# Sparse attention of a two-block layer: keys and values in the heads' own width, two heads at a time, last selection between the first steps

### Which function is being tuned?

```python
def dsa_branch(q, c_kv, q_idx, k_idx, w_idx, w_uk, w_uv, rel_bias):
    q_lat = jnp.einsum('bshd,hcd->bshc', q, w_uk)
    def block(args):                                  # one block of 128 queries
        dots = jnp.einsum('bqhd,bsd->bqhs', qi, k_idx)
        score = jnp.einsum('bqh,bqhs->bqs', wi, jax.nn.relu(dots))
        score = jnp.where(causal[None], score, -jnp.inf)
        _, idx = lax.top_k(score, topk)               # 128 keys per query
        ...
        logits = jnp.einsum('bqhc,bqkc->bqhk', ql, c_sel) * ATT_SCALE + bias
        probs = jax.nn.softmax(logits, axis=-1)
        return jnp.einsum('bqhk,bqkc->bqhc', probs, c_sel)
    o = jnp.einsum('bshc,hcd->bshd', o_lat, w_uv)
```

### What was edited?

1. Keys and values are brought to the heads' width before the attention. `wuk` is turned (`uturn`, L1121 after the change), four products 128x512 make `kh` (two heads each, in the upper and lower 64 rows), four make `v_tok` (all heads by 128 tokens each). `qlat`, `ckv_tok`, `olat` and the products with `wuv` behind the attention are gone.
2. The steps become 16 pair-steps `s`: pair `s // 4`, block `BLOCK_ORDER[s % 4]` = 0, 3, 2, 1. The two heads' logits are two matmuls 64 rows deep in the row halves, into two banks; their values two matmuls 64 columns wide in the column halves, into one bank, accumulated over the key blocks. The factors are 8 matmuls of 64 columns a pair, and DVE multiplies a pair's values by them once (`scale_pair`), between the two heads of the next pair's block 2. Values come two pair-steps later, transposes one.
3. The 16 rounds of `top8(1)` move from ahead of the attention to behind its first six half-steps: 2, 2, 3, 3, 3, 3.
4. `_rates` gives 3, 2, 3, 2, 3, 2 pieces to the first six half-steps, 2, 2, 2, 8 to the last four: 60 pieces in all, 52 are left to the recurrence.
5. At the end the load of `masks` waits for the last bias sum, and DVE makes the running sums (L2468 before) without first waiting for the last head's factors.

```diff
-_rates = [1 + (a % 5 == 4) for a in range(GAP2)] + [8]
+_rates = [3 - a % 2 for a in range(6)] + [1 + (a % 5 == 4) for a in range(6, GAP2 - 3)] + [2, 2, 2, 8]
@@ order of the uses of the three banks
-for _a in range(DSA_STEPS + 4):
-    if _a < DSA_STEPS:
-        _aux("logit", _a)
-    if 2 <= _a < DSA_STEPS + 2:
-        _aux("turn2", _a - 2)
-    if _a in YA_AT:
-        _aux("ya", YA_AT[_a])
+for _s in range(PAIR_STEPS + 2):
+    for _n in range(2):
+        if _s < PAIR_STEPS:
+            _aux("logit", 2 * _s + _n)
+    for _n in range(2):
+        if 1 <= _s <= PAIR_STEPS:
+            _aux("turn2", 2 * (_s - 1) + _n)
@@ PE, a pair-step
+            for s in range(PAIR_STEPS + 2):
+                if s < PAIR_STEPS:
+                    p, i = pair_step(s)
+                    end = (i + 1) * P
+                    banks = [aux_wait("logit", 2 * s + n) for n in range(2)]
+                    for n, dst in enumerate(banks):
+                        rows = slice(64 * n, 64 * n + 64)
+                        mm(dst[:, 0:end], qa[rows, p, i * P:end], kh[rows, p, 0:end], start=True,
+                           stop=True).then_inc(aux_ready, 1)
+                fill("proj2", FILL2[2 * s])
+                if s >= 2:
+                    pair_values(s - 2)
+                if 1 <= s <= PAIR_STEPS:
+                    for n in range(2):
+                        a = 2 * (s - 1) + n
+                        dst = aux_wait("turn2", a)
+                        pe.wait_ge(exp2_done, a + 1)
...
+                fill("proj2", FILL2[2 * s + 1])
@@ ACT, a pair-step (after the exponentials of both heads)
+                for t in closed(FILL2[2 * s]):
+                    keep_gate(t)
+                if s >= 5 and s % QB == 1:
...
+                    fn(rstd[:, :], stat_bank[:, :], ACT.Copy).then_inc(factors_kept, 1)
+                if 1 <= s <= PAIR_STEPS:
+                    n = (pair_step(s - 1)[1] + 1) * P
+                    for m in range(2):
+                        b = 2 * (s - 1) + m
+                        act.wait_ge(aux_ready, AUX["turn2", b] + 1)
+                        fn(attn2_t[:, m, 0:n], aux_bank("turn2", b)[:, 0:n], ACT.Copy).then_inc(
+                            aux_sem("turn2", b), 1)
@@ DVE, behind each half-step
-                for _r in range(TOPK // 16 if n >= TILES2.index("gate0") - 2 else 0):
-                    top8(1)
-            selected(1)
+            rounds = [2, 2, 3, 3, 3, 3]
...
+                    for _r in range(rounds[a] if a < len(rounds) else 0):
+                        top8(1)
+                    if a == len(rounds) - 1:
+                        selected(1)
```

More of the change, by code:

```diff
@@ new lines, in pair_values @@
+            def pair_values(s):
+                p, i = pair_step(s)
+                dst = tile_bank("dsa", p)
+                if s % QB == 0:
+                    wait_bank("dsa", p)
+                    wait(aux_read("vlat", DSA_PAIRS - 1))
+                if s % QB == QB - 1:
+                    pe.wait_ge(sums_inverted, p + 1)
+                    if p:
+                        pe.wait_ge(factors_kept, p)
+                    else:
+                        pe.wait_ge(rstd_ready, STAT["kidx"] + 1)
+                    for j in range(QB):
+                        for n in range(2):
+                            column = key_factors(p)[:, QB * n + j:QB * n + j + 1]
+                            step = mm(stat_bank[64 * n:64 * n + 64, j * P:(j + 1) * P],
+                                      column.broadcast_to([P, 64]), ident[:, :], start=True, stop=True)
+                    step.then_inc(factors_ready, 1)
+                for n in range(2):
+                    wait(aux_read("turn2", 2 * s + n))
+                for j in range(i + 1):
+                    for n in range(2):
+                        first = 64 * (2 * p + n)
+                        step = mm(dst[64 * n:64 * n + 64, i * P:(i + 1) * P], v_tok[:, j, first:first + 64],
+                                  attn2_t[:, n, j * P:(j + 1) * P], start=(j == 0), stop=(j == i))
+                if s % QB == QB - 1:
+                    step.then_inc(head_ready, 1)
@@ L2372, in take_tile2 @@
                 elif kind == "qa":
[L2373 to L2375 removed]
+                    dst = qa[:, t, :]
                 elif kind == "i":
@@ L2471, in make_sum, with scale_pair @@
                     sum_.then_inc(sums_ready, 1)
[L2474 to L2484 removed]
+            def scale_pair(p):
+                dve.wait_ge(factors_kept, p + 1)
+                dve.wait_ge(head_ready, HEADS + p + 1)
+                v.tensor_tensor(ya[:, p, :], tile_bank("dsa", p)[:, :], rstd[:, :], ALU.mult).then_inc(
+                    tile_sem("dsa", p), 1)
+                wait(tile_read("dsa", p))
+                dve.sem_inc(chunk_ready, 1)
+            rounds = [2, 2, 3, 3, 3, 3]
+            for s in range(PAIR_STEPS):
+                p, i = pair_step(s)
+                end = (i + 1) * P
+                for n in range(2):
+                    a = 2 * s + n
                     dve.wait_ge(bias_mask_ready, a + 1)
@@ new lines, in _ @@
+                    if n == 0 and s >= 6 and s % QB == 2:
+                        scale_pair((s - 6) // QB)
+            dve.wait_ge(exp2_done, DSA_STEPS)
+            dve.wait_ge(factors_ready, DSA_PAIRS - 2)
+            v.reciprocal(key_factors(DSA_PAIRS - 1), key_sums(DSA_PAIRS - 1)).then_inc(sums_inverted, 1)
+            make_forget(0)
+            make_forget(1)
+            make_keys(0)
+            step(v.memset(pair_d[:, :, :], 0.0))
+            dve.wait_ge(aux_ready, AUX["turn2", DSA_STEPS - 1] + 1)
@@ L2522, in make_qk @@
+            for n in range(3):
+                make_sum(0, n)
             def make_qk(h, l):
```

270 lines of the change are left out of this document (104 added, 166 removed).

### What did one profiled run look like?

The page is one execution under the profiler, slowest core; times in us unless marked ns, Lnnn a source line. Parts: engine busy times, 40 slices in busy tenths (PEclk is TensorE's granted clock), DMA queues, the critical chain, the costliest instruction groups (busy, mean ns, idle before and its releaser), DMA issues.

```text
span 1892.8 us, 23659 instructions
## 1 busy us (share of the span) xinstructions
PE 1821.3 (96%) x8356; PEld 1469.0 (78%) x8356; DVE 1089.7 (58%) x1658; ACT 665.9 (35%) x1010; POOL 207.6 (11%) x272
## 2 busy tenths in 40 slices
PE   6998999999999999999989998999898999999988
PEld 4676888888888888888866776789776888888866
DVE  6565588888334655542262677587666655552265
ACT  5333333333223222222243334565453322232244
POOL 2332000000000000000024454433000000000000
PEclk9999999999999999999999999999999999999999
DMA  4677232323222222232222233232341323233211
GB/s 157 61 84 45 89 111 100 100 90 117 94 87 89 89 100 100 90 117 92 83 87 69 95 126 134 73 108 77 117 143 57 102 98 100 92 119 106 83 61 73
DMA packets 55459, 180.61 MB, mean 95 GB/s; under 512 B 6336, under 2 KB 7104, under 8 KB 55392
## 3 DMA queue, kind: packets, MB, share of 16 engines
q1 hardware_dynamic: 43344, 157.33, 24.8%
q10 hardware_dynamic: 12048, 22.40, 7.6%
HBM read 167.65 MB, written 12.06 MB: 95 GB/s over the span
## 4 chain that ended last, share of the span: by engine, by line
PE 82%; DVE 10%; ACT 3%; DMA 2%; issue 2%; ACTq 0%; POOL 0%; SPq 0%; DVEq 0%
PE bank L801 20%; PE bank L802 20%; PE bank L803 20%; PE bank L823 3%; PE bank L825 2%; PE bank L824 2%; DVE score L2399 2%; PE bank L897 2%; PE bank L898 1%; PE bank L899 1%; DVE best L2398 1%; DMA raw<-in_w_proj 1%; PE bank L839 1%; PE bank L1148 1%; PE bank L1232 1%
## 5 line engine op out<-in xcount | busy, mean ns | idle before, releaser
L1341 ACT ACTIVATE w_hi<-raw 128x1024 fp32r<-128x1024 f32 (+2 forms) x281 | 305.0, 1089 | 737.1 <-PE bank L803 625.4
L801 PE MATMUL bank<-a_hi,w_hi 128*128 128x512 f32 x1192 | 467.0, 392 | 3.1 <-DVE gate L2383 2.1
L803 PE MATMUL bank<-a_hi,w_lo 128*128 128x512 f32 x1192 | 464.7, 390 | 0.0
L802 PE MATMUL bank<-a_lo,w_hi 128*128 128x512 f32 x1192 | 464.5, 390 | 0.0
L1957 DVE TENSOR_TENSOR w_lo<-raw,w_hi 128x1024 fp32r<-128x1024 f32 (+2 forms) x222 | 284.2, 1280 | 255.3 <-ACT w_hi L1341 242.0
L801 PEld LDWEIGHTS bank<-a_hi,w_hi 128*128 128x128 f32 x1192 | 224.2, 188 | 57.9 <-issue 7.7
L715 POOL TENSOR_TENSOR w_lo<-raw,w_hi 128x256 fp32r<-128x256 f32 x196 | 150.1, 798 | 1018.0 <-ACT w_hi L1341 1018.0
L803 PEld LDWEIGHTS bank<-a_hi,w_lo 128*128 128x128 f32 x1192 | 224.1, 188 | 47.4
L802 PEld LDWEIGHTS bank<-a_lo,w_hi 128*128 128x128 f32 x1192 | 224.1, 188 | 45.7
L801 PE MATMUL bank<-h_hi,w_hi 128*128 128x512 f32 x528 | 205.4, 389 | 0.0
L802 PE MATMUL bank<-h_lo,w_hi 128*128 128x512 f32 x528 | 205.4, 389 | 0.0
(11 more groups left out here) (330 smaller groups left out, 2315.5 us busy)
## 6 DMA issues: line engine op xcount, KB each, us to landing
raw<-in_w_up SPq DMA_DIRECT2D x132, 512.0 KB, 3.4
raw<-in_w_down SPq DMA_DIRECT2D x48, 704.0 KB, 4.0
raw<-in_w_proj SPq DMA_DIRECT2D x59, 512.0 KB, 3.5
raw<-in_w_wo SPq DMA_DIRECT2D x8, 512.0 KB, 3.6
raw<-in_w_branch SPq DMA_DIRECT2D x16, 256.0 KB, 2.7
gates_in<-spill ACTq DMA_DIRECT2D x16, 256.0 KB, 2.9
raw<-in_w_out SPq DMA_DIRECT2D x8, 512.0 KB, 3.9
raw<-in_w_ple SPq DMA_DIRECT2D x8, 512.0 KB, 3.4
```

What stands on the lines that cost most here:

```text
L801: mm(dst[:, :], wh, hi[:, k, :], start=(first and c == 0), stop=False)
L802: mm(dst[:, :], wh, lo[:, k, :], start=False, stop=False)
L803: step = mm(dst[:, :], wl, hi[:, k, :], start=False, stop=(last and c == n - 1))
L1341: fn(w_hi[:, slot, 0:size], raw[:, slot, 0:size], ACT.Copy).then_inc(unit_high, 1)
```

### How long did it take before?

| | us |
|---|---|
| median of 3 runs | 1894.69 (1892.78 to 1895.48) |
| time of the profiled execution | 1894.94 |
| its span, first to last instruction | 1892.8 |
| PE busy in the span | 1821.3 (96%) |
| DVE, ACT, POOL busy | 1089.7, 665.9, 207.6 |
| chain of work that ended last, share on PE, on DVE | 82%, 10% |
| first logits of the sparse attention, from the span's start | 1150.0 |

### Faster or slower?

| | before | after |
|---|---|---|
| median, us | 1894.64 (4 runs, 1892.78 to 1895.48) | 1911.65 (4 runs, 1909.58 to 1914.62) |
| profiled execution, us | 1894.94 | 1914.62 |
| its span | 1892.8 | 1912.8 |
| first logits, from the span's start | 1150.0 | 1153.7 |
| last exponential ends | 1231.55 | 1255.39 |

The changed kernel is 17.0 us slower by the medians, 19.7 by the two profiled executions. The forecast was 1905, 10.1 slower.

A forecast was written before the change was run, and what follows sets the result against it. PE bounded the old attention; the new one was to be held by engines waiting in a loop. Projection 0.6, attention 14.7, recurrence -7.2 and clock 2 sum to +10.1 on 1894.94: 1905 us, range 1899 to 1911.

The forecast's parts named there:

- Projection stage: PE behind the projection tiles: new products 2.80 us three times and 1.74 once, 0.6 us more in all.
- The first pair: Attention's beginning: DVE's late first sum and queued rounds delay PE; second pair starts 36.0 us after the first logits.
- The loop: Pair-steps wait on logits, DVE half-steps, second exponential and ACT's copy: 3.4, 6.2, 5.8, 4.1 us by block, 19.5 a pair.
- PE's own work for a pair: Attention: logits 3.0, transposes 2.2, values 2.8, factors 1.0 and 9.3 pieces 7.0, together 16.0 us.
- The last pair: Fourth pair to its block 1: 3.4 + 8.1 + 5.8 = 17.3 us, with one more `keep_gate` of 1.93.
- The clock: PE at 1.2 GHz behind idle times of the first pair, felt at the second pair's start: 2 us (0 to 4).
- The recurrence: After the attention, 52 pieces for 62: head 0 about 2.0 us back, heads 1 to 3 5.2; 7.2 us earlier.
- B: Rival: PE remains the bound behind the beginning, 16.0 against 19.5 us a pair; 1891 us (1889 to 1893), chance 0.13.
- C: Rival: the clock falls in the short stalls of every pair-step; +19 us, 1924 us, chance 0.10.
- D: Rival: column halves don't run beside each other for 128 columns; +6.6 us values, +3 factors, 1908 us, chance 0.07.
- The size of the saving: PE has about 15 us less to do, from logits, values, `ya` and factors, less 0.6 behind the projection tiles.

The follow-up runs named there:

- both edits: Changed kernel, each head's transposes copied on ACT right behind its own exponential, and the 16 rounds moved back ahead of the attention: 1882.24 us.

### Why the prediction came out as it did

**The mechanism was right in the main, its sum 7 us short.** Forecast +10.1, measured +17.0.

- *Projection stage*, forecast +0.6: the drains show +0.25. The 3.5 us beside it in the profiled execution belong to no step of the change.
- *The first pair*, forecast 36.0 us: 36.4 (1153.72 to 1190.11), with a stall of 6.82 where 7 was worked out and a first sum at +4.58 for +4.65. Block 2 started at +19.5, as forecast; the two steps behind it missed by +0.8 and -0.4, which in part cancel, so the end is nearer than the steps. That it rests on the queued rounds was shown by moving them back.
- *The loop*. Block 3: forecast 6.2, measured 6.22. Block 2: 5.8, measured 6.1. Block 1: 4.1, measured 4.75 and 4.2. Block 0: 3.4, measured 3.4 and 4.1. From block 3 to block 3: 19.5, measured 20.5. Blocks 3 and 2, where PE waits for ACT's copy, came out as the loop's terms say, within 0.3 (the order on ACT is the cause, and `keep_gate` with the factors is 7.4 us of it). **The step that failed is in blocks 1 and 0**: the prediction gave them the loop's length too, but PE did not wait there. Its own work was as long or longer, and it goes with the pieces: block 1 took 4.75 with three pieces and 4.20 with two, block 0 took 3.40 with two and 4.09 with three. PE's own work for a pair, taken at 16.0, was 16.9 and 17.3 (17.9 less 0.6 of waits) in the kernel with the copies between the exponentials. The longer of the two had to be taken step by step, and not once for the pair.
- *The last pair*: the fourth pair's start to its block 1, forecast 17.3, measured 19.1 (1232.69 to 1251.81). Block 0 is 0.7 of the difference, and the step from block 2 to block 1, at a clock of 0.76, is 1.0 (6.8 for 5.8).
- *The clock*, forecast 2 us: the two stretches at 0.72 and 0.76 stand at the second pair's start (5.63 us, where the same step at full clock took 4.09) and in the last pair's block 2 (6.83 for 6.09). That is 1.5 and 0.7, so 2.3.
- In sum the last exponential came 20.1 us later than before, counted from the first logits, for 14.7 and 2 forecast. **This is one half of the miss** (3.4 us): 0.3 is the clock, 0.4 the first pair, 0.9 the three later steps of block 2, 1.6 the steps in which PE's own work was the bound, and 0.2 the rest.
- *The recurrence*, forecast 7.2 us earlier, **is the other half**: 4.1. Head 0 was to give back 2.0 and gave 0.4. From the last exponential to DVE's first products it took 12.1 us (forecast 11.3, before 12.6). From there to head 1's first products it was 19.3 us, as before. This reading failed too: I read 1267.11 as head 1's first products. They are at 1263.41:

```profile
1263.41 0.83 DVE L2531 TENSOR_TENSOR qk<-hk,decay 128x256 f32<-128x256 f32 x1
```

  So head 0's stretch was 19.3 us before, and not 23.0. The weight split that it lost (two for three) saved no time, and the stretch now ended on a wait for another engine:

```profile
1286.80 0.78 DVE L2549 TENSOR_TENSOR qk<-hk,decay 128x256 f32<-128x256 f32 x1 [1.23 <-ACT decay L1789]
```

  Heads 1 to 3 with what follows gave 3.6 for 5.2 forecast: heads 2 and 3 gave 4.7, but head 1 took 21.5 us where it had taken 20.4, at a mean clock of 0.94 behind a stall of PE of 1.92 us.

**The rivals.** B (PE stays the bound) was not this kernel's case, but it is what the kernel becomes when the copies stand elsewhere; my 1891 for it was too high for a kernel with both edits and 3 us too low for one that keeps its rounds. C: the clock did not swing in the short stalls. Between 1196.0 and 1236.8, with stalls of 0.96 to 2.19 us before two of every four pairs of logits, it stayed at 1.00; it fell behind the stalls of 6.82, 3.54 and 3.65, and once, in the recurrence, behind one of 1.92. The Trainium skill ("TensorE: Matmul & The Clock Gate", section on psum-queue depth-cycling) tells of a kernel in which brief idle times between groups of matmuls made the clock swing; in this stretch the trace does not show that. It is not excluded for stalls of this length: in the kernel with `keep_gate` behind the copies the clock was 0.50 behind a stall of 2.20. D: two column halves of 128 columns do overlap, 0.26 us a pair for 0.38 in a row. By the rule that the prediction cites from the Trainium skill ("TensorE: Matmul & The Clock Gate", Part 3: weight loads overlap running matmuls only in other row groups), the order of the halves could make no difference; the runs show 3.8 us.

**The size of the saving** was right: 15 us less work for PE forecast, 15.1 found by busy time once nothing else held PE up. The kernel as a whole got 12.2 of it (12.6 with the old table of pieces); where the rest went was not traced.

### What carries over to other kernels?

When a change widens a step so that it uses more PSUM banks in one go than there are spare ones, write down for each bank which instruction frees it, and what stands ahead of that instruction on its engine; copies that free a bank belong ahead of work that nobody waits for, and between two instructions that wait for another engine. Work that is hidden in an idle stretch must not be queued behind the event that ends the stretch. And before a change is given up as slower, look whether any engine is busy throughout. Here none was, and two changes of order turned 17 us lost into 12 gained.

### What did the runs show of the hardware that was not expected?

- The same stall on PE, 2.50 and 2.51 us at the same place in two executions, was followed once by full and once by half clock (0.92 and 1.65 us for the same four matmuls), which made 2.9 us of difference between two single profiles (DVE's maxima are 0.44 us apart before it and 3.33 behind it). In the kernel with `keep_gate` behind the copies, a stall of 2.20 was followed by half clock (0.50 from 1196.2 to 1199.5, and 1.23 us for logits that take 0.70), where the changed kernel's 2.19 at the same place was not. Such places can spread a kernel's times; the kernel with both edits ran from 1880.17 to 1885.66, though what made that spread was not traced.
- Products 64 columns wide, with 128 streamed columns, cost 0.19 us each when neighbours share the column half and 0.13 when they take turns: the gain from taking turns is a third, not a half.
